# The first weight load waits for the first tile of x instead of the sixth

**Trace summary.** How to read it: one execution, slowest core, us unless ns; L and a number is a source line. 1 busy time by engine, 2 the same in 40 slices (tenths; PEclk the granted TensorE clock), 3 DMA queues, 4 the chain that set the end, 5 groups by cost and what they waited for, 6 DMA issues and landing times.

```text
span 1546.5 us, 21443 instructions; the slowest of 8 cores (1538.1 to 1546.5 us)
## 1 busy us (share of the span) xinstructions
PE 1341.2 (87%) x7446; PEld 667.6 (43%) x7446; DVE 564.5 (37%) x864; ACT 615.3 (40%) x1047; POOL 114.8 (7%) x220
## 2 busy tenths in 40 slices
PE   4799999866634899999999999988599979999996
PEld 3344444322212344444444444457465533444444
DVE  2312112259996322121232221239655543211123
ACT  3511112389983521111331111357599944111111
POOL 1111110001000001110001100001100000100000
PEclk9799999977756999999999999999699998999998
DMA  8997771226333357790537693327920003653002
GB/s 191 171 173 137 135 140 28 42 41 110 69 55 62 65 89 127 135 152 14 95 57 122 118 155 59 61 47 135 174 44 2 1 0 62 102 100 64 1 10 99
DMA packets 39982, 133.13 MB, mean 86 GB/s; under 512 B 6536, under 2 KB 10304, under 8 KB 39752
## 3 DMA queue, kind: packets, MB, share of 16 engines
q0 software_dynamic: 31488, 119.81, 45.8%
q1 hardware_dynamic: 7664, 11.73, 2.3%
q10 hardware_dynamic: 728, 0.23, 0.1%
HBM read 245.22 MB, written 6.32 MB: 163 GB/s over the span
## 4 chain that ended last, share of the span: by engine, by line
PE 71%; DVE 15%; ACT 7%; issue 4%; DMA 2%; DVEq 0%; POOL 0%; SPq 0%; ACTq 0%; POOLq 0%
PE ps L462 37%; PE ps L490 17%; PE ps L533 3%; ACT s_hT L796 3%; PE ps L709 3%; PE ps L713 3%; PE ps L691 3%; DVE s_xc L1141 2%; DVE s_xn L1044 2%; DMA s_unit<-mod_w 2%; DVE s_qkv L1206 1%; PE ps L440 1%; DVE s_iu L1158 1%; DVE s_iu L1164 1%; DVE s_iu L1167 1%
## 5 line engine op out<-in xcount | busy, mean ns | idle before, releaser
L462 PE MATMUL ps<-s_hT,s_unit 128*128 128x512 bf16 x2816 | 621.4, 382 | 15.5 <-ACT s_hT L796 15.5
L462 PEld LDWEIGHTS ps<-s_hT,s_unit 128*128 128x128 bf16 x2816 | 274.2, 98 | 345.8 <-issue 25.9
L490 PE MATMUL ps<-s_act,s_unit 128*128 128x512 bf16 x1408 | 317.1, 381 | 0.0
L1107 DVE TENSOR_TENSOR s_act<-s_sg,ps 128x512 bf16<-128x512 f32 x176 | 120.7, 687 | 481.8 <-PE ps L462 453.3
L833 ACT ACTIVATE s_sg<-ps 128x512 f32<-128x512 f32 x176 | 104.5, 595 | 460.4 <-PE ps L462 460.4
L490 PEld LDWEIGHTS ps<-s_act,s_unit 128*128 128x128 bf16 x1408 | 138.0, 98 | 165.3 <-issue 4.0
L778 ACT ACTIVATE s_sq<-s_xT 128x512 bf16<-128x512 f32 x112 | 69.1, 627 | 339.6 <-DVE s_xT L1061 335.7
L1061 DVE SCALAR_TENSOR_TENSOR s_xT<-ps,s_coefg,s_xT 128x512 f32<-128x512 f32 x96 | 71.3, 749 | 285.0 <-PE ps L490 244.9
L965 ACT ACTIVATE s_PT<-ps,s_maskb 128x512 bf16<-128x512 f32 x192 | 124.5, 687 | 3.3 <-PE ps L691 2.6
L1355 POOL DMA_DIRECT2D s_unit<-ffn_w_gu x88 | 46.8, 541 | 647.0 <-PE ps L462 245.7
L796 ACT ACTIVATE s_hT<-s_xn,s_coef 128x512 bf16<-128x512 f32 x96 | 72.9, 806 | 38.0 <-DVE s_xn L1044 38.0
(11 more groups left out here) (141 smaller groups left out, 939.1 us busy)
## 6 DMA issues: line engine op xcount, KB each, us to landing
s_unit<-ffn_w_gu POOLq DMA_DIRECT2D x88, 512.0 KB, 6.3
s_unit<-mod_w POOLq DMA_DIRECT2D x72, 512.0 KB, 7.8
s_unit<-ffn_w_down POOLq DMA_DIRECT2D x32, 704.0 KB, 7.9
s_xtok<-xin SPq DMA_DIRECT2D x8, 512.0 KB, 10.8
s_unit<-lru_w_in POOLq DMA_DIRECT2D x8, 512.0 KB, 6.9
y<-s_ytok SPq DMA_DIRECT2D x8, 512.0 KB, 2.7
s_unit<-att_w_qkv POOLq DMA_DIRECT2D x6, 512.0 KB, 5.6
s_unit<-lru_w_out POOLq DMA_DIRECT2D x4, 512.0 KB, 8.3
```

What stands on the lines that cost most here:

```text
L462: mm = PE.matmul(ps[b][:], sv[:, dc, g, :], hT[:, dc, half(tt)], start=(dc == 0), stop=(dc == DC - 1))
L490: mm = PE.matmul(ps[b][:], sv[:, fc, :], act[:, fc, half(tt)], start=(fc == 0), stop=(fc == FC - 1))
L1107: DVE.tensor_tensor(out=act[:, j, half(tt)], in0=sg[k % 4][:], in1=p[:], op=ALU.mult).then_inc(prod_at[f], 1)
```

**Old kernel.**

- time, median of 3 runs: 1549.06 us (1547.4 to 1727.06)
- profiled execution: 1547.66 us
- its span, slowest core: 1546.5 us (cores from 1538.1)
- TensorE matmul busy: 1341.2 us (87%)
- chain that ended last: TensorE 71%, VectorE 15%, ScalarE 7%, DMA 2%
- weight queue: 31488 packets, 119.81 MB, 45.8% of the 16 DMA engines' span

**Task.**

```python
def modulation(cvec, w, b):
    m = jax.nn.silu(cvec) @ w + b
    return m.reshape(cvec.shape[0], N_SUB, 3, D_MODEL)

def sub_in(x, g, m, sidx):
    shift, scale = m[:, sidx, 0], m[:, sidx, 1]
    return rmsnorm(x, g[sidx]) * (1 + scale[:, None, :]) + shift[:, None, :]

def swiglu(h, w_gu, w_down):
    gt, up = jnp.split(h @ w_gu, 2, axis=-1)
    return (jax.nn.silu(gt) * up) @ w_down
...
for layer in range(DEPTH):
    g = norm_g[layer]
    mp = modulation(c_ctx[None], mod_w[layer], mod_b[layer])
    xp = xp + 0.5 * sub_gate(mp, 0) * swiglu(sub_in(xp, g, mp, 0), ffn_w_gu[layer, 0], ffn_w_down[layer, 0])
    ...
```

**Patch.** One line. GpSimd's wait ahead of the first weight load is for tile 0 of x, and not for tile 5. The order of the loads and all other waits stay.

```diff
         def pool_program():
 
-            POOL.wait_ge(xtok_in[5], 16)
+            POOL.wait_ge(xtok_in[0], 16)
             for key in loads:
                 i, _ = slot_want[key]
                 un, s_in = units[i], slot_in[i]
```

**Estimate beforehand.** Transfers were taken to bound the start until the first FFN matmul at 56.14 us, TensorE alone the rest. A 2.2 us gain less about 0.5 gave 1546.5 us, range 1543 to 1552.

**Effect.** New time over old: 1.0013, so close to no change.

The change made the kernel slower, by little: 1551.03 us against 1549.16 us, the medians of 22 runs each. The ratio is 1.0013 with a 95% interval of 1.0007 to 1.0019. Ratios, intervals and the medians of the experiments leave out executions in which a whole die (four cores) lost granted clock, and in the first four experiments, all on one chip, two neighbouring cores often ran at a mean granted clock of 0.91 to 0.927 (the others at 0.928 or more) and took up to some 20 us longer, in the kernel before as well, so there the traces are read and the times only bound the answer.

The account below looks back on a forecast made before the run.

Parts of the forecast that it names:

- the price: At the start, x and constants share DMA engines with the earlier weights and land later, mostly hidden: about 0.5 us lost.
- the gain in the transfers: DMA holes at 16 to 20 us get filled, so the same bytes finish about 2.2 us earlier.
- x lands late: Last four x tiles land near 30 us or later, not near 18; much is hidden, TensorE needing them at 32.28.
- the prediction's strongest rival: x gets a fifth of the engines, lands at 45 us, delays the first FFN matmul: about 1556 us; no separate chance.
- the size of two terms: Before the modulation matmuls: constants 1 or 2 us late, against some 3 to 5 us of room.
- the room: Chain through the squares has some 3 to 5 us to spare until the last modulation tile lands at 47.24.
- what is lost at the start arrives: After the first FFN matmul TensorE alone is the chain, so gains or losses before 56 us reach the end nearly whole.

Follow-up runs that it names:

- the first four experiments: Kernel before with last constant held back: 1.008; changed kernel with six constants by GpSimd: 1.0028; VectorE's chain moved, tile 0: 1.0024, tile 5: 0.9987.
- a later run: The changed kernel itself, unaltered, run again on another chip: 1550.84 us, ratio 1.0009 to the kernel before.

**Why the prediction was wrong.**

The prediction was 1546.5 us: a gain of 2.2 us from weights that start earlier, less a price of 0.5 us. The kernel lost 1.9 us. The step that failed is the price. The prediction saw that the constants could come late and took it as hidden, 1 or 2 us of lateness against 3 to 5 us of room; the runs showed 4.3 us of lateness against 2.0 us of room.

**The main cause.** The small constants (twelve loads, 0.23 MB, on their own queue) landed 4.3 us later, at 20.12 us and not at 15.86 (means of the cores), while the weights now share the DMA engines with them. TensorE starts with the constants, and a serial chain of nearly fixed length hangs on them (transposes, small VectorE operations, copies and squares of x): the first modulation matmul came 24.4 to 24.7 us after them in all six profiled executions that keep this chain, and the first FFN matmul another 12.2 to 12.7 us later where that chain ended last. The chain had 2.0 us of room under the weights. The other 2.3 us pushed the first FFN matmul from 54.70 to 56.96. Two runs show it from both sides. With the weights left as before and only the last constant held back, so that the constants were in at 24.64 us, the first FFN matmul came at 61.62, and the runs in which no core lost clock took 1554.76 us in the median beside 1549.22 of such runs of the kernel before. With the weights early as in the change and three small loads issued earlier by GpSimd, the constants were in at 17.23, and the median was 1548.34 us beside 1550.84 of the change and 1548.78 of before on the same chip. That the chain counts, and not only its start, a third change shows: with VectorE's small operations on the recurrence's parameters moved behind it, the chain was 4.1 us shorter, and the first FFN matmul came at 53.96 with the early weights and at 55.03 with the weights as before.

**Right: the gain in the transfers.** In the kernel before the DMA engines had holes worth about 2.2 us between x and the weights, and the prediction took these, and no more, as the gain. The last mod_w tile did land 2.3 us earlier, at 43.36 and not 45.70. With six of the constants issued ahead of the weights, so that they were not late, the first FFN matmul came at 52.58, 2.1 us ahead of before, so the gain at the start is real and was covered up. That it also shows in the time of the slowest core was not measured without loss of clock.

**Right, and without effect: x lands late.** The last x tile was expected near 30 us and came at 30.7 (18.8 before). TensorE took up the second half of x at 35.65, after VectorE and ScalarE were through with the first, and did not wait for the transfer. With six constants issued ahead of the weights, x landed as late (31.6) and the first FFN matmul came earlier than before. So the prediction's strongest rival, x in at 45 us and a time of 1556, did not happen; the loss came through the constants, for which it had named no rival.

**Wrong: the size of two terms.** The constants were to come 1 or 2 us late: it was 4.3. The small loads are issued one by one, the last at 6.3 to 8.7 us by core, and in the kernel before they were in 8.3 us after that (mean of the cores); with the weights under way it was 12.8 us. From 8 to 16 us the weights' queue, absent before, took 33% of the engines' time beside x with 58%, and in those 8 us the constants' queue got 348 packets through and not 394 (means of the cores; on core 5, where it was most, 327 and not 444). The Trainium skill states how queues share an engine, in "DMA: Bandwidth & Descriptors", section "Queues, rings and completion order": each DMA engine goes round the queues that have work and takes a packet from each in turn. The trace agrees as far as it shows that all three queues move in the same stretch; the order of single packets was not read, so why it was 4.3 us and not 2 stays open.

**Wrong: the room.** The chain through the squares was to have some 3 to 5 us of room until the last modulation tile landed: it was 2.0 us. The prediction gives no working for its 3 to 5. On the one core that its rows show, TensorE came to the modulation matmuls at 41.38 us and the last tile landed at 47.24, 5.9 us later. But the matmuls of the earlier tiles stand in between: the eight tiles' matmuls took 3.85 us where no weight was waited for (core 0 of the kernel after), which leaves 2 to 2.5 us. With 12.3 us from the first modulation matmul to the first FFN matmul, the compute chain of before would have ended at 40.40 + 12.3 = 52.7 against 54.70. On the even cores, whose weights land 3 to 4 us sooner, the room was about 1.3 us, on the odd ones 2.7. With both sizes put right the prediction's own account gives 4.3 - 2.0 = 2.3 us lost at the first FFN matmul, as measured.

**Right: what is lost at the start arrives, roughly.** The first FFN matmul came 2.3 us later and the time rose by 1.9; with the constants held back it was 6.9 and 5.5, and with three of them issued ahead of the weights 3.8 and 2.5. So two thirds to four fifths arrived, and what became of the rest was not read. It isn't exact for a single core: in the changed kernel's profiled execution core 1 began the first FFN at 58.18 and spanned 1542.9 us, core 5 at 57.66 and 1548.8.

**What to carry to other kernels.**

Before a load is started earlier, look for the small transfers that are in flight at that time and ask what waits for them: here a serial chain that opens with 0.23 MB cost more than the bulk transfer gained. When a chain ends with a transfer, work out when the compute chain beside it would have ended, to the last of its instructions and on every core, because that gap is all that the change can use up before it turns into a loss. Here the remedy for the loss is in the order of the small loads: with three of them ahead of the weights it was gone (1548.34 us beside 1548.78 before). A time clearly better than before was not shown.

**What was not expected of the hardware.**

On the chip of the first four experiments two neighbouring cores (0 and 1, 2 and 3, ...) often lost clock together. In the profiled execution of the changed kernel with six constants issued by GpSimd ahead of the weights, cores 2 and 3 had 0.918 and 0.920 with spans of 1553.0 and 1553.1 us, and all others 0.929 or more and 1544.6 or less. The stretches of core 2 in that execution (us, then PE, PEld, DVE, ACT and POOL busy, granted clock, DMA share, GB/s) show where:

```profile
450.00:500.00 50.00, 22.50 (x76) 9.03 (x77) 33.06 (x41) 18.46 (x23) 3.17 (x6) 0.58 0.35 53
500.00:550.00 50.00, 44.34 (x163) 17.97 (x162) 19.80 (x31) 24.84 (x35) 2.12 (x4) 0.77 0.33 53
550.00:600.00 50.00, 50.00 (x234) 21.80 (x233) 9.68 (x16) 8.38 (x15) 5.28 (x10) 0.87 0.62 102
```

In the first stretch VectorE comes to the end of the recurrent block (33 of 50 us busy, TensorE 22.5); then TensorE works off the block's output projection, and at 529 us the next FFN starts. Core 0 of the same execution had 0.64, 0.90 and 1.00 there. The kernel before showed such cores in 11 of 28 runs on that chip and in none of 18 on the other. On the first chip the kernel with six constants issued earlier showed them in all 12 runs; on the other, the changed kernel and the one with three constants issued earlier showed them in none of 16. Why one chip and some kernels show it more was not settled: two cores that start the first FFN together are not enough, as a later run showed with 0.07 us between them and 0.936 on both.
